# An output projection of 2048 tokens by seven block products a pair of token tiles, its token sums on GpSimd

### What does this kernel compute?

```python
# first block
y = g[:, :, 0] * (a @ w_branch_a[layer]) + g[:, :, 1] * (b @ w_branch_b[layer])
x = x + y @ w_out[layer]
# second block
merged = gate_a * (y_a @ w_proj_a[l]) + gate_b * (y_b @ w_proj_b[l])
y = merged @ w_out[l]
x = x + gate * _rms(y, g_post[l])
```

### What does the change do?

The output part no longer goes tile by tile but by pairs of tiles, eight pairs. For each pair the 2x2 block product (two tiles, two halves of the inner dimension, two halves of the columns) is made by seven products of sums of blocks in place of eight products of blocks. A product is 4 row blocks by 3 matmuls of 512 columns: 12 matmuls, 84 a pair.

- The sums of weight blocks (four, 128x2048) are made by VectorE in the last units of the merge part; seven weight blocks are split in place of eight.
- `y` goes to DRAM unit by unit and is loaded again by pairs. Its four sums a pair (128x512 each) are made by VectorE for the first two pairs (`sum_y`) and by GpSimd for the other six (`sum_later`).
- ScalarE makes the seven high parts of a pair (`high_y`), VectorE the seven low parts (`low_y`).
- Products share banks of PSUM: ScalarE copies three partial results of a pair out (`keep`), TensorE goes on adding to the bank, and VectorE adds the final parts to the copies (`add`). `finish` adds `x` (and scales, in the second block).
- Products run in the order P1 of a pair, P4 of the pair before, P5, P6, P2, P3, P7. `AT` gives the place of a product in that list; the loops of all engines over `q` follow it.
- The weights of the merge part lie in another order in on-chip memory.

```diff
+def product_order(pairs):
+
+    P1, P5, P6, P2, P7, P3, P4 = range(7)
+    sequence = []
+    for p in range(pairs):
+        sequence += [(p, P1)] + ([(p - 1, P4)] if p else []) + [(p, x) for x in (P5, P6, P2, P3, P7)]
+    sequence.append((pairs - 1, P4))
+    return sequence, {product: q for q, product in enumerate(sequence)}
...
-    yT = sb("yT", [P, T, KD, P], F32)
...
+    SEQUENCE, AT = product_order(PAIRS)
+    N = len(SEQUENCE)
+    SUMMED = {P5: 1, P7: 2, P6: 3, P4: 4}
...
+    def at(p, b):
+        return {P6: P4, P4: P6}.get(b, b) if p // 2 % 2 else b
+
+    def raw_of(p, b):
+        return y_raw[p % 2][at(p, b)]
+
+    def low_of(p, b):
+        return y_lo[p % 2][at(p, b)]
...
+    def x_out(p, i):
+        if p % 2 == 0:
+            return gates[:, i].rearrange("p b n -> p (b n)")
+        return (in_raw[:, 0:2] if i else y_out[:]).rearrange("p b n -> p (b n)")
+
+    def quarter(p, x):
+        j = x % 2
+        return x_out(p, x // 2)[:, j * BANK:(j + 1) * BANK]
+
+    def banks(p):
+        n = 3 * (p % 2)
+        return [b_ps[m // 2][:, m % 2] for m in (n, n + 1, n + 2)]
+
+    def start(p):
+        return 7 * p - 1
+
+    def finish_at(n):
+        p, i = divmod(n, 2)
+        return AT[p, P4 if i else P3] + (3 if second else 1 if i else 2)
...
+            def store_y(u):
+                tg, dc = divmod(u, KD)
+                sp.wait_ge(summed, u + 1)
+                sp.dma_start(c.yT[:, 4 * tg:4 * tg + 4, dc], y_out[:, u % 2].rearrange("p (i t) -> p i t", t=P)
+                             ).then_inc(y_stored[u % 2], 16)
+
+            def load_y(p):
+                for b, k0, i in ((Y11, 0, 0), (S1, 0, 1), (Y22, KB, 1), (Y12, KB, 0)):
+                    sp.dma_start(raw_of(p, b), c.yT[:, 2 * p + i, k0:k0 + KB]).then_inc(y_loaded[p % 2], 16)
+
+            def load_x(n):
+                sp.dma_start(x_in, x_dram[rows(n), :]).then_inc(x_loaded, 16)
...
+                store_y(u)
+                if u in WEIGHTS_AT:
+                    load_wo(WEIGHTS_AT.index(u))
+                if u == LAST:
+                    sp.wait_ge(weighed, LAST)
+                    for s in (0, 1):
+                        sp.wait_ge(y_stored[s], 16 * KD // 2)
+                    load_y(0)
+            sp.wait_ge(weighed, UNITS_ALL)
             for s in (0, 1):
-                sp.wait_ge(stored[s], 16 * T // 2)
+                sp.wait_ge(y_stored[s], 16 * UNITS_ALL // 2)
+            load_y(1)
+            load_x(0)
+            for q in range(N + 6):
+                for p in range(2, PAIRS):
+                    if q == AT[p - 2, P2] + 1:
+                        sp.wait_ge(product_done, AT[p - 2, P2] + 1)
+                        load_y(p)
+                for n in range(T):
+                    if q == finish_at(n) + 1:
+                        p, i = divmod(n, 2)
+                        sp.wait_ge(out_done, n + 1)
+                        if n + 1 < T:
+                            load_x(n + 1)
+                        sp.dma_start(out_dram[rows(n), :], x_out(p, i)).then_inc(stored[2 * (p % 2) + i], 16)
...
+            def sum_later(p):
+                y = [raw_of(p, b) for b in range(7)]
+                pool.wait_ge(y_loaded[p % 2], 64 * (p // 2 + 1))
+                pool.wait_ge(product_done, AT[p - 2, P4] + 1)
+                nc.gpsimd.tensor_tensor(y[S3], y[Y11], y[S1], ALU.subtract).then_inc(y_part, 1)
+                nc.gpsimd.tensor_tensor(y[S1], y[S1], y[Y22], ALU.add).then_inc(y_part, 1)
+                pool.wait_ge(y_part, 3 * (p - 2) + 2)
+                nc.gpsimd.tensor_tensor(y[S2], y[Y22], y[S3], ALU.subtract).then_inc(y_part, 1)
+                pool.wait_ge(y_part, 3 * (p - 2) + 3)
+                nc.gpsimd.tensor_tensor(y[S4], y[Y12], y[S2], ALU.subtract).then_inc(y_summed, 1)
+
+            def root(n):
+                s = n % 2
+                pool.wait_ge(squared, n + 1)
+                nc.gpsimd.tensor_tensor(stat[:, s, 1:2], stat[:, s, 0:1], c.eps[:, 0:1], ALU.add).then_inc(meaned, 1)
+                pool.wait_ge(meaned, n + 1)
+                nc.gpsimd.tensor_tensor(stat[:, s, 2:3], stat[:, s, 1:2], c.minus_half[:, 0:1], ALU.pow).then_inc(powered, 1)
+
+            for q in range(N + 3):
+                for p in range(PAIRS):
+                    if second and q == AT[p, P3] + 2:
+                        root(2 * p)
+                    if second and q == AT[p, P4] + 1:
+                        root(2 * p + 1)
+                for p in range(2, PAIRS):
+                    if q == start(p - 1) + 2:
+                        sum_later(p)
...
+            def high_y(p):
+                s = p % 2
+                act.wait_ge(y_summed, p + 1)
+                if p >= 2:
+                    act.wait_ge(product_done, AT[p - 2, P4] + 1)
+                for b in NEEDED:
+                    nc.scalar.activation(y_hi[s][b], raw_of(p, b), ACT.Copy).then_inc(y_hi_done[s], 1)
+
+            def keep(p, x):
+
+                i = x // 2
+                act.wait_ge(product_done, AT[p, {X11: P1, X22: P5, X12: P6}[x]] + 1)
+                if p == 0:
+                    act.wait_ge(summed, UNITS_ALL)
+                elif p == 1:
+                    for s in (0, 1):
+                        act.wait_ge(y_stored[s], 16 * UNITS_ALL // 2)
                 else:
-                    act.wait_ge(weighed, LAST)
-                    act.wait_ge(summed, GROUPS)
-                nc.scalar.activation(y_hi[:, t % 2], tile(t), ACT.Copy).then_inc(y_hi_done, 1)
+                    act.wait_ge(stored[2 * (p % 2) + i], 16 * (p // 2))
+                nc.scalar.activation(quarter(p, x), banks(p)[1 if x == X22 else 0], ACT.Copy).then_inc(kept, 1)
+
+            def square(n):
+                p, i = divmod(n, 2)
+                if i:
+                    act.wait_ge(product_done, AT[p, P4] + 1)
+                    nc.scalar.activation(quarter(p, X21), banks(p)[0], ACT.Copy).then_inc(taken, 1)
+                    act.wait_ge(taken, p + 1)
+                act.wait_ge(added, 3 * p + 2 + i)
+                if n >= 2:
+                    act.wait_ge(out_done, n - 1)
+                nc.scalar.activation(b_ps[3][:].rearrange("p j n -> p (j n)"), x_out(p, i), ACT.Square, scale=D ** -0.5,
+                                     accum_out=stat[:, i, 0:1]).then_inc(squared, 1)
...
+            high_y(0)
+            act.wait_ge(wo_summed, SUMMED[P4])
+            act.wait_ge(wo_lo_done[P6], 1)
+            high_block(P1)
+            act.wait_ge(wo_loaded[3], 16)
+            act.wait_ge(weighed, LAST + 6)
+            high_block(P2)
+            act.wait_ge(wo_lo_done[P2], 1)
+            high_block(P4)
+            act.wait_ge(wo_loaded[2], 16)
+            act.wait_ge(weighed, UNITS_ALL)
+            high_block(P3)
+            for q in range(N + 3):
+                for x, pos in ((X11, P1), (X22, P5), (X12, P6)):
+                    for p in range(PAIRS):
+                        if q == AT[p, pos] + 1:
+                            keep(p, x)
+                if q == 1:
+                    act.wait_ge(wo_lo_done[P3], 1)
+                    high_block(P7)
                 if second:
-                    act.wait_ge(produced, t + 1)
-                    if t >= 2:
-                        act.wait_ge(out_done, t - 1)
-                        act.wait_ge(stored[t % 2], 16 * (t // 2))
-                    nc.scalar.activation(x_out[:, t % 2], o_ps(t), ACT.Square, scale=D ** -0.5,
-                                         accum_out=stat[:, t % 2, 0:1]).then_inc(squared, 1)
+                    for p in range(PAIRS):
+                        if q == AT[p, P3] + 2:
+                            square(2 * p)
+                        if q == AT[p, P4] + 1:
+                            square(2 * p + 1)
+                for p in range(1, PAIRS):
+                    if q == start(p - 1) + 3:
+                        high_y(p)
...
+            def low_block(b):
+                dve.wait_ge(wo_hi_done[b], 1)
+                nc.vector.tensor_tensor(WEIGHTS_LO[b], WEIGHTS_RAW[b], f32(WEIGHTS_HI[b]), ALU.subtract).then_inc(wo_lo_done[b], 1)
+
+            def sum_y(p):
+                s = p % 2
+                y = [raw_of(p, b) for b in range(7)]
+                dve.wait_ge(y_loaded[s], 64 * (p // 2 + 1))
+                step(nc.vector.tensor_tensor(y[S3], y[Y11], y[S1], ALU.subtract))
+                nc.vector.tensor_tensor(y[S1], y[S1], y[Y22], ALU.add)
+                step(nc.vector.tensor_tensor(y[S2], y[Y22], y[S3], ALU.subtract))
+                nc.vector.tensor_tensor(y[S4], y[Y12], y[S2], ALU.subtract).then_inc(y_summed, 1)
+
+            def low_y(p, some):
+                s = p % 2
+                for n in some:
+                    b = NEEDED[n]
+                    dve.wait_ge(y_hi_done[s], 7 * (p // 2) + n + 1)
+                    nc.vector.tensor_tensor(low_of(p, b), raw_of(p, b), f32(y_hi[s][b]), ALU.subtract).then_inc(y_lo_done[s], 1)
...
```

(187 more changed lines are left out.)

61 lines of the change are left out of this document (36 added, 25 removed).

### What did one profiled run look like?

How to read it: one execution, slowest core, us unless ns; L and a number is a source line. 1 busy time by engine, 2 the same in 40 slices (tenths; PEclk the granted TensorE clock), 3 DMA queues, 4 the chain that set the end, 5 groups by cost and what they waited for, 6 DMA issues and landing times. The chain is left out here.

```text
span 3233.7 us, 43574 instructions
## 1 busy us (share of the span) xinstructions
PE 3030.6 (94%) x15436; PEld 2461.9 (76%) x15436; DVE 2020.8 (62%) x3934; ACT 1678.4 (52%) x2700; POOL 1123.7 (35%) x848
## 2 busy tenths in 40 slices
PE   7995999989997899998999979997999999989998
PEld 7994888767885567775778858876887778878787
DVE  7774889989998556555541156667654766443432
ACT  4544679855994667774111033335776577631121
POOL 3451012200221556662222233325555654532232
PEclk9997999999998899999999989998999999999999
DMA  5666433353333631105652245435444544455522
GB/s 172 204 193 199 135 106 89 103 180 112 93 94 126 220 119 48 42 24 165 171 146 102 98 150 151 149 122 194 146 139 146 191 150 127 140 169 154 150 92 91
DMA packets 426561, 436.47 MB, mean 135 GB/s; under 512 B 30976, under 2 KB 320128, under 8 KB 426240
## 3 DMA queue, kind: packets, MB, share of 16 engines
q1 hardware_dynamic: 422672, 426.65, 42.6%
q10 hardware_dynamic: 3696, 7.34, 0.6%
HBM read 277.42 MB, written 156.50 MB: 134 GB/s over the span
## 5 line engine op out<-in xcount | busy, mean ns | idle before, releaser
L1444 PE MATMUL p_pr<-p_hT,p_w_hi 128*128 128x512 f32 x896 | 354.2, 395 | 14.4 <-POOL p_w_lo L1197 9.6
L1445 PE MATMUL p_pr<-p_hT,p_w_hi 128*128 128x512 f32 x896 | 351.9, 393 | 0.0
L1446 PE MATMUL p_pr<-p_hT,p_w_lo 128*128 128x512 f32 x896 | 351.5, 392 | 0.0
L2980 PE MATMUL p_pr<-t2h_high,p_w_hi 128*128 128x512 f32 x784 | 316.0, 403 | 24.0 <-POOL p_w_lo L2729 10.8
L1725 POOL TENSOR_TENSOR a_prob<-a_prob,a_inv 128x1024 f32<-128x1024 f32 (+12 forms) x104 | 250.7, 2419 | 210.1 <-DVE a_inv L1770 209.9
L1197 POOL TENSOR_TENSOR p_w_lo<-p_w_raw,p_w_hi 128x256 fp32r<-128x256 f32 x144 | 107.4, 778 | 601.7 <-DVE p_level L1334 390.9
L2981 PE MATMUL p_pr<-t2h_low,p_w_hi 128*128 128x512 f32 x784 | 308.1, 393 | 0.0
L2982 PE MATMUL p_pr<-t2h_high,p_w_lo 128*128 128x512 f32 x784 | 307.0, 392 | 0.0
L1237 ACT ACTIVATE p_relu<-p_isc,p_level 128x2048 int8<-128x2048 f32 (+5 forms) x192 | 276.9, 1444 | 22.1 <-DVE p_level L1334 17.4
L900 PE MATMUL t_pj_ps<-t_w_hi,t_hT_slot 128*128 128x356 f32 (+2 forms) x768 | 271.6, 354 | 11.7 <-DVE t_w_lo L734 5.5
L1745 DVE CUSTOM_DVE_ANT_0 a_prob<-a_s_ps,a1n_mask 128x512 f32<-128x512 f32 (+3 forms) x320 | 189.4, 608 | 141.5 <-PE a_s_ps L1879 136.9
(11 more groups left out here) (298 smaller groups left out, 7286.0 us busy)
## 6 DMA issues: line engine op xcount, KB each, us to landing
o_gates<-s_gT SPq DMA_DIRECT2D x64, 512.0 KB, 4.9
p_w_raw<-in_w_in SPq DMA_DIRECT2D x56, 512.0 KB, 4.4
t2n_w_raw<-in_w_in SPq DMA_DIRECT2D x56, 512.0 KB, 4.9
s_hT<-t_hT_slot SPq DMA_DIRECT2D x16, 1024.0 KB, 6.4
s_qT<-t_qT_slot SPq DMA_DIRECT2D x32, 512.0 KB, 5.1
p_hT<-s_hT SPq DMA_DIRECT2D x32, 512.0 KB, 9.8
s_gT<-p_o_sb SPq DMA_DIRECT2D x64, 256.0 KB, 4.8
s_gT<-keep_tables SPq DMA_DIRECT2D x64, 256.0 KB, 4.6
```

Source lines behind the costliest of these rows:

```text
L1444: nc.tensor.matmul(pr[n % NPR][:], wh, hi, start=(k == 0), stop=False)
L1445: nc.tensor.matmul(pr[n % NPR][:], wh, lo, start=False, stop=False)
L1446: last = nc.tensor.matmul(pr[n % NPR][:], wl, hi, start=False, stop=(k == KD - 1))
L2980: nc.tensor.matmul(pr[bank][:], wh, hi, start=opens and k == 0, stop=False, skip_group_check=True)
```

### How fast was the old version?

| what | us |
|---|---|
| time, median of 3 runs (lowest to highest) | 3233.03 (3231.9 to 3233.42) |
| the profiled execution: its own time | 3235.39 |
| the profiled execution: span in the trace | 3233.7 |
| TensorE busy | 3030.6 (94%) |
| VectorE busy | 2020.8 (62%) |
| ScalarE busy | 1678.4 (52%) |
| GpSimd busy | 1123.7 (35%) |

### Faster or slower?

Change in run time: +0.71%.

The changed kernel takes 3254.79 us (median of 4 runs, 3251.51 to 3261.03) against 3232.47 us of the kernel before on the same chip: 22.3 us more, a ratio of 1.0071 with a 95% interval from 1.0059 to 1.0083. It is slower. The profiled execution of the changed kernel took 3251.51 us; its span is 3249.8 us, against 3233.7.

A forecast was written before the change was run, and what follows sets the result against it. TensorE was taken to bound both output parts. Fewer matmuls -43.5, first block +3, second block +15, starts +14 and ends +4 sum to -7.5 us: 3225.5 us, predicted as 3225, between 3207 and 3243.

The forecast's parts named there:

- Fewer matmuls: Both output parts: a pair drops from 96 matmuls to 84, saving 21.8 us in each block, 43.5 in all.
- First block, the copy just fits: First block's output part: sums, high parts and copy of P6 take 10.5 us against four products' 10.9; perhaps 3 us lost.
- Second block, 2.5 us in each of six pairs: Second block's output part: copy, square and root precede the sums, so P7 waits about 2.5 us in six pairs, 15 us.
- what comes ahead of the sums: Second block: a copy, the square (1.03 us) and the root (0.55 us) precede the sums, near 2.9 us together.
- the way to the other side: During the sums GpSimd and VectorE slow each other: P7 waits 2 us longer in twelve pairs, 24 us more; slower 0.20.
- Starts: Start of each output part: VectorE's last weight splits and pair 1's sums delay pair 0's P7; 7 us each, 14 total.
- Ends: The ends of the output parts grow by some 2 us each, 4 us in all.

### Why was the prediction wrong?

The forecast was 3225 us, 7.5 us faster: 43.5 us fewer matmul time, less 36 us of waits and longer ends. The kernel became 22.3 us slower. P1 to P7 are the seven products of a pair of tiles; TensorE makes P7 of a pair last but for P4, and P7 adds onto a bank that ScalarE must have copied after P6.

**Main cause, shown.** In the second block P7 waits 3.23 us in six of eight pairs for a 0.6 us copy that stands on ScalarE behind seven high parts, which wait for GpSimd's sums; after each wait TensorE runs for some 3 us at its lower clock. A pair takes 24.16 us where 84 matmuls at 0.227 us need 19.0 and the kernel before needed 21.76. With that copy alone moved ahead of the high parts, the second block's output part fell from 194.4 to 160.4 us, and the kernel was 14.8 us faster than the one before.

- **Fewer matmuls, 43.5 us: right.** 192 matmuls at 0.227 us. With the copy moved and TensorE's last merge units evened out, 33.4 us of it shows in the output parts.
- **First block, the copy just fits (10.5 us against 10.9), some 3 us lost: right in kind.** After pair 0 no pair waits for it.
- **Second block, 2.5 us in each of six pairs, 15 us: the step that failed, the mechanism right and the size half.** It cost 6 x (24.16 - 19.04) = 31 us. Of the 16 us that it was short, 11 are the clock and 4 the wait itself.
  - The wait was counted as idle time alone. TensorE's matmuls after it start 0.43 us apart for some 3 us, as its granted clock is 0.56 there, and a pair loses 24.16 - 19.04 - 3.23 = 1.9 us by that. With 14 matmuls that nobody reads put into each wait, the clock stayed and the part took 10.4 us less.
  - The wait was 3.23 us in place of 2.5. The sums were priced at about 5.4 us, as GpSimd takes alone, though VectorE scales and adds `x` at the same time; they took 7.1 us (the two in the middle 2.27 and 2.15, against 1.29). The high parts, priced at 4.4 us, took 3.7, and what comes ahead of the sums took 2.6 in place of 2.9, so the errors cancel in part. With VectorE's two operations put behind the sums, all four took 1.28 to 1.29 us, the wait fell to 1.39 us, the clock held, and the kernel took 3234.4 us, no different from the one before. The prediction named this effect only as the way to the other side.
- **Starts, about 7 us net in each block, 14 in all: a second term that failed, too small by half.** Against the kernel before, the gap ahead of the first product grew by 7.3 us in each block; P7 of pair 0 waits 4.7 us more, and the clock is lost after both. At 10.88/48 us a matmul, the first block's output part is 10.7 us over its 672 matmuls, where that of before was 2.2 over its 768; with the gap that makes 15.8 us. The same count in the second block, less the 31 us of the six pairs, gives 15. What was missed, besides the clock, is that the last four merge units end 2.72 us apart (four first halves, then four second halves), so VectorE has 1.92 us of gating and its splits for P1 bunched at the end. With TensorE making these units one after the other, the gap was 3.77 and 0.40 us, and the kernel 14 us faster than the change.
- **Ends, 2 us each: about right.** The last one grew by 1.49 us; that of the first block wasn't read by itself.

With these sizes the same sum is -43.5 + 31 + 15.8 + 15 + 1.5 = +20 us, near the 22.3 measured. The second block's wait and the starts were each about 16 us too small. With the starts eased alone, by the evened units, the kernel was still 8.2 us slower than the one before; with the sums undisturbed it was even; with the copy moved, so that the wait was gone, it was 14.8 us faster. What the sum lacked altogether is the clock: over and above 0.227 us a matmul and the idle times of 0.5 us or more, the two output parts hold some 22 us in matmuls that come further apart, where those of before held 2.

The Trainium skill bears on both sizes. "SBUF — State Buffer", section "Who interferes with whom", says that a VectorE instruction with two inputs in SBUF contends with a GpSimd instruction that reads SBUF, and that this contention is an exclusive lock on a pair of ports that the two share. The trace agrees: 1.28 us became 2.23 on VectorE and 2.27 on GpSimd. "TensorE: Matmul & The Clock Gate", Part 1, says that the array is throttled by default and activity releases it. The trace agrees: 0.56 of the full clock after 3.23 us of idle time, and 1.00 with that time filled.

### What carries over to other kernels?

On an engine that works in order, look at what stands behind each operation that waits: a short copy that TensorE needs must not stand behind a batch that is needed later. When the waits are estimated, take the durations of engines that run at the same time, and allow at every idle time of TensorE for what it may then cost to run at the lower clock. And a stage that gets shorter makes the work that prepares it denser: see when, not only how much, the earlier stage hands it its inputs.

### What did the hardware show that was not expected?

**GpSimd and VectorE took turns.** The timeline of the changed kernel, both engines:

```profile
3128.44 1.28 POOL L2252 TENSOR_TENSOR r_y_raw_more<-r_in_raw 128x512 f32<-128x512 f32 x1
3128.58 2.23 DVE L2426 SCALAR_TENSOR_TENSOR o_gates<-o_gates,o_stat,keep_gpost_gate 128x1024 f32<-128x1024 f32 x1 [5.07 <-POOL o_stat L2264]
3129.68 2.27 POOL L2253 TENSOR_TENSOR r_in_raw<-r_in_raw,r_y_raw_more 128x512 f32<-128x512 f32 x1
3130.84 2.19 DVE L2429 TENSOR_TENSOR o_gates<-o_gates,o_src 128x1024 f32<-128x1024 f32 x1
3132.03 2.15 POOL L2255 TENSOR_TENSOR r_in_raw<-r_y_raw_more 128x512 f32<-128x512 f32 x1
```

Each operation ends about its own length after the other engine's has ended: the scaling at 3130.81, 1.1 us after the first sum (3129.72); the second sum at 3131.95, 1.1 us after the scaling; the addition at 3133.03, 1.1 us after that. The ends fit engines that stand still for each other's turn, and not two that are both a little slower. The scaling was free of this before, where it read its first input from PSUM: it took 1.28 us beside a 2.41 us operation of GpSimd. The change put that input into SBUF. The addition of `x` was not free of it before either, so the trace of the kernel before could have priced it: 2.17 us beside GpSimd, again ending 1.1 us after GpSimd's operation, and 1.23 us at the end of the kernel, where GpSimd was done.

```profile
3107.52 2.41 POOL L2154 TENSOR_TENSOR o_in_lo<-o_yT,o_in_hi 128x1024 fp32r<-128x1024 f32 x1
3107.52 1.28 DVE L2336 SCALAR_TENSOR_TENSOR o_gates<-o_b_ps,o_stat,keep_gpost_gate 128x1024 f32<-128x1024 f32 x1 [7.39 <-POOL o_stat L2175]
3108.84 2.17 DVE L2339 TENSOR_TENSOR o_gates<-o_gates,r_x_in 128x1024 f32<-128x1024 f32 x1
...
3228.51 1.23 DVE L2339 TENSOR_TENSOR o_gates<-o_gates,r_x_in 128x1024 f32<-128x1024 f32 x1
```

**Filling idle time paid.** 84 matmuls that nobody reads, in six waits, took the second output part from 194.4 to 184.0 us.

**The length of an idle time alone didn't tell whether it cost clock.** After the six waits of 1.39 us the granted clock was 1.00; after the six of 3.23 us matmuls ran 0.43 us apart for about 3 us. Single waits of other lengths went either way. In the run with the copy moved, 1.82 us of idle time was followed by a granted clock of 0.67 over 5.1 us in the first block, and of 1.00 in the second. In the kernel before, it was 1.00 over 5.0 us after 2.10 us of idle time, and 0.67 over 5.2 us after 1.91. In the changed kernel's second merge part it was 1.00 after 3.38 us. What decides is not settled by these runs.
